# One layer of a hybrid decoder: 16 more tokens leave the dense u matmuls

## What was changed

The last 16 of the 48 gathered tokens also leave the u matmuls, which shrink to 240 columns, three per weight pair; the wide form (512 and 256 columns, halves summed on VectorE) is gone. For these 16 tokens GpSimd gathers u rows (16 gathers of 128 rows, 4 KB each) into two buffers, and VectorE takes dot products with replicated token rows from key 92 on. Two of these gathers are issued for each head of GpSimd's last scatter batch, one after every second scatter. 160 tokens are scattered (160 instructions instead of 192), and 48 are placed by one-hots, in 12 groups of 4 instead of 4 groups. The second token tile is scattered as one set of 4 instructions per head instead of two such sets; a head's set still waits until all earlier instructions of its set have landed.

```diff
-HT = 64
+UT = T - NSB
+HT = 32
-SETS = ((0, 0, 64, 8), (0, 64, 64, 8), (1, 0, 32, 4), (1, 32, 32, 4))
+SETS = ((0, 0, 64, 8), (0, 64, 64, 8), (1, 0, 32, 4))
+TILE_SETS = ((0, 1), (2,))
-HALVES = 0
-WEAVE = 92
-WIDE0 = 80
+WEAVE = 80
+LATE0 = 76
-ROUTE0 = 95
+ROUTE0 = 84
+RSTEP = 3
+HALVES_TO = 80
+XREP_KEY, DOT0 = 90, 92
+NUG = 2
...
+        def dot_key(c):
+            return DOT0 + 15 * c // 8
...
+            def u_rows(c):
+                if c == 0:
+                    pool.wait_ge(s_sbk, 64)
+                    pool.wait_ge(s_xg, 1)
+                if c >= NUG:
+                    pool.wait_ge(s_dot, c - NUG + 1)
+                nc.gpsimd.indirect_dma_start(out=ug[c % NUG][:], out_offset=None, in_=urow,
+                                             in_offset=bass.IndirectOffsetOnAxis(ap=idx_v[:, NDA + c:NDA + c + 1], axis=0)).then_inc(s_ug[c % NUG], 16)
...
-                    for k in (2 * t, 2 * t + 1):
+                    for k in TILE_SETS[t]:
                         nr = SETS[k][3]
                         if h:
                             pool.wait_ge(s_sca[k], 16 * nr * h)
                         for r in range(nr):
                             nc.gpsimd.indirect_dma_start(
                                 out=wmap, ...).then_inc(s_sca[k], 16)
+                            if b == len(BATCHES) - 1 and r % 2:
+                                u_rows((nr * (h - h0) + r) // 2)
+
+            for c in range(2 * (BATCHES[-1][2] - BATCHES[-1][1]), NDB):
+                u_rows(c)
...
+            act.wait_ge(s_dot, NDB)
+            nc.scalar.activation(aw_s[:, NDA:NSD], dots[:], ACT.Gelu).then_inc(s_dg, 1)
...
+            def u_dot(c):
+                dve.wait_ge(s_ug[c % NUG], 16 * (c // NUG + 1))
+                row = ug[c % NUG]
+                V.scalar_tensor_tensor(row[:], row[:], 1.0, xrep[:], ALU.mult, ALU.mult,
+                                       accum_out=dots[:, c:c + 1]).then_inc(s_dot, 1)
...
             for j in range(KEYS):
-                if j >= WIDE0:
-                    wide_sum(j)
...
+                if j == XREP_KEY:
+                    dve.wait_ge(s_xrb, 16 * (P // NSB + 1))
+                    V.tensor_tensor(xrep[:], xrep[:], ug0[:], ALU.mult).then_inc(s_xg, 1)
...
+                if dot < NDB and j == dot_key(dot):
+                    u_dot(dot)
+                    dot += 1
...
                 for c in range(DC):
-                    pe.matmul(dst, uh[:, c], xt[:, c, 0], start=(c == 0), stop=False)
-                    pe.matmul(dst, uh[:, c], xt[:, c, 1], start=False, stop=False)
-                    last = pe.matmul(dst, ul[:, c], xt[:, c, 0], start=False, stop=(c == DC - 1))
+                    pe.matmul(dst, uh[:, c], xt[:, c, 0, 0:UT], start=(c == 0), stop=False)
+                    pe.matmul(dst, uh[:, c], xt[:, c, 1, 0:UT], start=False, stop=False)
+                    last = pe.matmul(dst, ul[:, c], xt[:, c, 0, 0:UT], start=False, stop=(c == DC - 1))
```

More of the change, by code:

```diff
@@ L74 @@
 FMA0, NVG = 12, 3
-NZERO = 6
+NZERO = 5
 WBK = 2
 NWB = KEYS // WBK
-SETS = ((0, 0, 64, 8), (0, 64, 64, 8), (1, 0, 32, 4), (1, 32, 32, 4))
+SETS = ((0, 0, 64, 8), (0, 64, 64, 8), (1, 0, 32, 4))
+TILE_SETS = ((0, 1), (2,))
 BATCHES = ((0, 0, 1), (0, 1, 3), (0, 3, 5), (0, 5, PH), (1, 0, 3), (1, 3, PH))
@@ L81, with build @@
 PARTS0 = 14
-HALVES = 0
-WEAVE = 92
-WIDE0 = 80
+WEAVE = 80
+LATE0 = 76
 RUN = 7
 GAINS = 6
-ROUTE0 = 95
-def build(nc, x, mem, par, wa, wx, w, keys_t, u_t, v, wmap, adump, sgate, sidx, xres, out):
+ROUTE0 = 84
[3 more added lines that the diff above has]
+NUG = 2
+def build(nc, x, mem, par, wa, wx, w, keys_t, u_t, urow, v, g_row, wmap, adump, sgate, sidx, xres, xrows, out):
     ctx = ExitStack()
@@ L101, in build @@
         K = 1024
-        act_s = at("act_s", 0, [KEYS, NS])
+        act_s = at("act_s", 0, [KEYS, NSA])
+        xrep = at("xrep", 16 * K, [D])
+        ug0 = at("ug0", 20 * K, [D])
         act_w = at("act_w", 24 * K, [KEYS, DT])
@@ L132, in build @@
         zeros = at("zeros", m + 4 * K, [512])
-        oh_i = at("oh_i", m, [2, GRP, P])
-        oh_j = at("oh_j", m + 4 * K, [2, GRP, P])
+        oh_i = at("oh_i", m, [GRP, P])
+        oh_j = at("oh_j", m + 2 * K, [GRP, P])
+        ug1 = at("ug1", m + 4 * K, [D])
         m += 8 * K
         kt3 = at("kt3", m, [3, OT])
[L137 to L146, removed]
+        gate_s = at("gate_s", m + 576, [NSD])
+        idx_v = at("idx_v", m + 768, [NSD], U32)
+        idx_a = at("idx_a", m + 960, [NDA], U32)
+        late = at("late", m + 1152, [2, OT])
+        aw_s = at("aw_s", m + 1536, [NSD])
+        w_s = at("w_s", m + 1728, [NSD])
+        stage_g = at("stage_g", m + 1920, [PH * TOPK])
+        stage_i = at("stage_i", m + 2432, [PH * TOPK], U32)
+        wblk = at("wblk", m + 1920, [2, WBK, WT])
+        sel = at("sel", m + 4480, [NS])
+        dots = at("dots", m + 4672, [NDB])
         cand = at("cand", m, [256])
@@ L154, in build @@
         dest = at("dest", m + 3 * K + 512, [PH * TOPK])
-        m += 4 * K + 512
-        gate = at("gate", m, [WT]); m += 768
-        widx = at("widx", m, [WT], U32); m += 768
+        m += 4 * K + 640
+        gate = at("gate", m, [WT]); m += 640
+        widx = at("widx", m, [WT], U32); m += 640
         tcol = at("tcol", m, [8]); m += 32
@@ L232, in build @@
         s_fold, s_shift = sem("s_sparse_folded"), sem("s_sparse_shifted")
-        s_us = sem("s_u_halves_added")
         s_stg, s_sst, s_sbk, s_ix = (sem(n) for n in (
             "s_sparse_staged", "s_sparse_stored", "s_sparse_back", "s_sparse_index"))
-        s_ag = [sem(f"s_act_gathered{i}") for i in range(-(-NSD // ACTB))]
+        s_ag = [sem(f"s_act_gathered{i}") for i in range(NDA // ACTB)]
         s_vg = [sem(f"s_v_rows{i}") for i in range(NVG)]
+        s_ug = [sem(f"s_u_rows{i}") for i in range(NUG)]
+        s_xrd, s_xrb, s_dot, s_dg = (sem(n) for n in ("s_x_rows_stored", "s_x_rows_back", "s_u_dot", "s_dot_gelu"))
+        s_xg = sem("s_x_rows_gained")
         s_ysp = sem("s_y_sparse")
@@ L322, in placed, with group_at @@
         def placed(j):
-            return GRP * max(0, min(NGRP, (j - ROUTE0) // 2 + 1))
+            return GRP * max(0, min(NGRP, (j - ROUTE0) // RSTEP + 1))
+        def group_at(j):
+            g, rest = divmod(j - ROUTE0, RSTEP)
+            return g if rest == 0 and 0 <= g < NGRP else None
+        def dot_key(c):
+            return DOT0 + 15 * c // 8
+        ug = (ug0, ug1)
         block = ctx.enter_context(nc.Block())
@@ L358, in _ @@
                     sp.dma_start(keys[:], keys_t).then_inc(s_keys, 16)
+            sp.wait_ge(s_xs, 4 * TT)
+            sp.dma_start(xrows, xs[P - NSB:P, 1]).then_inc(s_xrd, 16)
             sp.wait_ge(s_pv, 8 + 4)
@@ L364, in _ @@
             sp.dma_start(xres, flat(xrt[:])).then_inc(s_xd, 16)
-            ad = adump.rearrange("(i j t) o -> i j (t o)", i=KEYS, t=NS)
+            ad = adump.rearrange("(i j t) o -> i j (t o)", i=KEYS, t=NSA)
             def dump(j0, j1):
@@ L379, in _ @@
                                          near[t0:t0 + nt, :].rearrange("t (r c) -> t r c", c=nc_)).then_inc(s_sst, 16)
-                if j == 96:
+                if j == XREP_KEY:
+                    sp.wait_ge(s_rt, TT * PH)
+                    sp.wait_ge(s_xrd, 16)
+                    for r in range(P // NSB):
+                        sp.dma_start(xrep[NSB * r:NSB * r + NSB], xrows).then_inc(s_xrb, 16)
+                    sp.dma_start(ug0[:], g_row.broadcast_to([P, D])).then_inc(s_xrb, 16)
+                if j == 93:
                     sp.wait_ge(s_sst, 64)
@@ L490, in act_rows @@
             def act_rows(c0, c1):
-                for c in range(c0, min(c1, NSD)):
+                for c in range(c0, min(c1, NDA)):
                     nc.gpsimd.indirect_dma_start(out=aw_s[:, c:c + 1], out_offset=None, in_=adump,
@@ L762, in gelu @@
             def gelu(j):
[L763 to L768, removed]
+                act.wait_ge(s_um, j + 1)
+                u = ubank(j)
                 n = placed(j)
@@ L774, in gelu @@
                     nc.scalar.activation(late[:, j % 2, 0:n], u[:, DT - n:DT], ACT.Gelu)
-                nc.scalar.activation(act_s[:, j], u[:, DT:T], ACT.Gelu).then_inc(s_ua, 1)
+                nc.scalar.activation(act_s[:, j], u[:, DT:UT], ACT.Gelu).then_inc(s_ua, 1)
             def onehots_j(g):
-                t0, slot = group_token(g) - HT, g % 2
-                if g >= 2:
-                    act.wait_ge(s_gm, g - 1)
+                t0 = group_token(g) - HT
+                if g:
+                    act.wait_ge(s_gm, g)
                 for k in range(GRP):
-                    last = nc.scalar.activation(oh_j[:, slot, k], iota[:], ACT.Square, scale=-1.0,
+                    last = nc.scalar.activation(oh_j[:, k], iota[:], ACT.Square, scale=-1.0,
                                                 bias=kt3[:, 1, t0 + k:t0 + k + 1])
@@ L785, in onehots_j @@
                 act.wait_ge(s_ojq, g + 1)
```

(80 more changed lines are left out.)

## The program it belongs to

```python
def peer_ffn(xn, w_q, sub_keys, u, v):
    ...                                   # routing: ids, gates (T, 8 * 16)
    def chunk(args):
        x_c, ids_c, g_c = args
        act = jax.nn.gelu(jnp.einsum('td,ted->te', x_c, u[ids_c]), approximate=False)
        return jnp.einsum('te,ted->td', g_c.astype(x_c.dtype) * act, v[ids_c])
    ...
# xn = rmsnorm(x, ln_ffn_g); peer_u, peer_v: (16384, 1024), float32
```

## The kernel as it stood

| what | value |
|---|---|
| device time, median of 3 (lowest to highest) | 971.55 us (971.28 to 972.2) |
| span of the profiled execution | 970.0 us |
| TensorE busy | 959.7 us, 99% |
| VectorE busy | 808.9 us, 83% |
| ScalarE busy | 542.7 us, 56% |
| GpSimd busy | 491.0 us, 51% |
| granted TensorE clock, mean | 1.000 |
| first u matmul, first wide u matmul pair (about), last u matmul | 281, 511, 650 us |

### Profiler output for the unedited kernel

The page is one execution under the profiler, slowest core; times in us unless marked ns, Lnnn a source line. Parts: engine busy times, 40 slices in busy tenths (PEclk is TensorE's granted clock), DMA queues, the critical chain, the costliest instruction groups (busy, mean ns, idle before and its releaser), DMA issues.

```text
span 970.0 us, 18017 instructions
## 1 busy us (share of the span) xinstructions
PE 959.7 (99%) x6807; PEld 918.2 (95%) x6807; DVE 808.9 (83%) x1575; ACT 542.7 (56%) x953; POOL 491.0 (51%) x315
## 2 busy tenths in 40 slices
PE   8999999999999999999999999999999999999997
PEld 8898799999999999999998888889999999999997
DVE  5988776456999999999988787768898899989987
ACT  7775456546555555554465565555555555555556
POOL 1001001001488888888888888827478882333310
PEclk9999999999999999999999999999999999999999
DMA  9699764534537787878778878878999999999992
GB/s 317 217 318 323 255 231 160 188 90 152 194 67 205 165 225 168 214 170 203 204 192 208 193 181 185 204 201 305 331 359 336 339 354 378 351 372 343 391 326 98
DMA packets 134265, 235.61 MB, mean 243 GB/s; under 512 B 38624, under 2 KB 87520, under 8 KB 133824
## 3 DMA queue, kind: packets, MB, share of 16 engines
q1 hardware_dynamic: 97552, 208.66, 64.2%
q0 software_dynamic: 36224, 25.70, 14.3%
q10 hardware_dynamic: 432, 0.57, 0.2%
HBM read 216.38 MB, written 17.97 MB: 242 GB/s over the span
## 4 chain that ended last, share of the span: by engine, by line
PE 54%; POOL 32%; issue 7%; DVE 3%; DMA 2%; ACT 1%; ACTq 0%; POOLq 0%; DVEq 0%
POOL wmap L478 32%; PE acc L1693 11%; PE bank L1693 11%; PE acc L1437 11%; PE bank L1694 5%; PE acc L1694 5%; PE acc L1419 4%; PE acc L1420 2%; PE acc L1423 1%; DVE wsp L891 1%; PE bank L1535 1%; DMA wblk<-wmap 1%; DMA wmap<-gate,widx 1%; PE bank L1390 1%; PE acc L1425 1%
## 5 line engine op out<-in xcount | busy, mean ns | idle before, releaser
L478 POOL DMA_INDIRECT wmap<-gate,widx x192 | 321.0, 1672 | 90.2 <-issue 59.4
L760 ACT ACTIVATE hl<-raw 128x1024 fp32r<-128x1024 f32 x192 | 202.8, 1058 | 86.9 <-PE bank L1659 41.6
L1142 DVE TENSOR_TENSOR hl<-raw,hl 128x1024 fp32r<-128x1024 f32 x99 | 120.9, 1221 | 24.9 <-ACT hl L760 24.6
L501 POOL DMA_INDIRECT vg<-v,idx_v x48 | 79.7, 1659 | 111.8 <-DVE acc_s L1283 90.8
L1626 PE MATMUL bank<-xt,hl 128*128 128x256 f32 x480 | 135.9, 283 | 0.0
L1627 PE MATMUL bank<-xt,hl 128*128 128x256 f32 x480 | 135.7, 283 | 0.0
L1628 PE MATMUL bank<-xt,hl 128*128 128x256 f32 x480 | 135.7, 283 | 0.0
L1149 DVE TENSOR_TENSOR hl<-raw,hl 128x512 fp32r<-128x512 f32 x186 | 119.4, 688 | 16.9 <-ACT hl L760 15.6
L1693 PE MATMUL bank<-whl,hl 128*128 128x416 f32 x380 | 121.0, 368 | 0.7 <-DVE acc L1291 0.7
L1693 PE MATMUL acc<-whl,hl 128*128 128x416 f32 x380 | 121.6, 370 | 0.1
L1658 PE MATMUL bank<-xt,hl 128*128 128x512 f32 x288 | 102.4, 399 | 0.0
(11 more groups left out here) (306 smaller groups left out, 2390.1 us busy)
## 6 DMA issues: line engine op xcount, KB each, us to landing
raw<-u_t SPq DMA_DIRECT2D x128, 512.0 KB, 4.6
raw<-v SPq DMA_DIRECT2D x128, 512.0 KB, 6.1
wmap<-zeros SPq DMA_DIRECT2D x6, 2048.0 KB, 11.6
wblk<-wmap SPq DMA_DIRECT2D x62, 192.0 KB, 6.3
wraw<-w_in SPq DMA_DIRECT2D x9, 1024.0 KB, 9.2
wraw<-w_pq SPq DMA_DIRECT2D x8, 1024.0 KB, 5.3
wraw<-w_ck SPq DMA_DIRECT2D x4, 1024.0 KB, 8.2
wraw<-w_cv SPq DMA_DIRECT2D x4, 1024.0 KB, 6.7
```

The source lines that it names most:

```text
L478: nc.gpsimd.indirect_dma_start(out=wmap, out_offset=bass.IndirectOffsetOnAxis(ap=set_ranks(widx, k)[:, h, r:r + 1], axis=0), in_=set_ranks ...
L760: nc.scalar.activation(eslot(k, 0, second), raw[:, k // 2, k % 2], ACT.Copy).then_inc(ready, 1)
L1142: V.tensor_tensor(eslot(k, 1, second), raw[:, k // 2, k % 2], eslot(k, 0, second).bitcast(F32), ALU.subtract).then_inc(ready, 1)
```

## Timing with the edit

Run time went up by 1.6%.

| kernel | device time, median (lowest to highest) | span of the profiled run | time of that run |
|---|---|---|---|
| before | 971.51 us (971.28 to 972.2) | 970.0 us | not listed |
| after | 987.06 us (984.4 to 989.37) | 986.0 us | 987.83 us |

The ratio of after to before is 1.0162, with a 95% interval of 1.0141 to 1.0183: the change makes the kernel 1.6% slower, by 15.6 us.

What follows compares the result with a forecast made beforehand. TensorE was taken to bound the u stage, its 7 us column gain cancelled by 7 us of one-hot groups; GpSimd's late u rows decide, about 10 us reaching TensorE: 971.5 plus 10 is 981.5 us, range 966 to 992.

Steps and rivals of the forecast that it cites:

- The wait between heads: GpSimd, second token tile: with one set, each head waits for the scatter just issued, 5.1 us until landing in the kernel before.
- When the rows come: GpSimd's second tile starts near 508 us, last batch near 545; first u rows land near 555, wanted by VectorE near 541.
- The tenth dot: VectorE's tenth dot product, due near 594 us, was forecast to come near 618 us.
- Heads with two gathers: GpSimd's heads that also issue two u gathers: about 14.5 us each, against 11.5 us for two dots on VectorE.
- How much of it reaches TensorE: VectorE works in order and prepares keys only four ahead, so about 10 us of the dots' lateness reaches TensorE.
- the change is worth nothing on TensorE alone: TensorE, u stage: about 7 us gained by fewer columns, 7 us lost to eight more one-hot groups.
- The columns: TensorE's u matmuls at 240 columns: 116 ns each, 2.78 us a key, gaining about 7 us in all.
- A one-hot group: TensorE's u stage: eight more one-hot groups at about 0.9 us each, costing 7 us.
- The way to the other side: No dot waits for rows and 240 columns run like 208 (113 ns): about 965 us; faster by over 0.2% given 0.24.

## Review

### Why the prediction was right, and what it had wrong

The change was forecast to cost 10 us (981.5 us, 966 to 992); it cost 15.6 us (987.06 us).

The main cause of the measured outcome: VectorE, which works in order, waited 19.5 us for u rows that GpSimd gathered late, and TensorE then stood 16.5 us for the one-hots behind the dots, and ran about 4.7 us slower after that at half clock. GpSimd was late because the second token tile now has one scatter set, so that each head waited for the scatter just issued. With those waits taken away (every odd head of that tile scattered into a second map that nobody reads, so its gates were left out) and every gather and dot kept, the kernel took 972.9 us; with the dots also starting four keys later, 968.0 us; with no gathers and dots at all, 966.1 us.

Point by point:

- **The wait between heads was right.** It was taken from the one place in the trace before where GpSimd waited for a scatter to land, 5.1 us. Measured were 5.4, 3.4 and 4.3 us in front of the first u gather. A head was put at 12.5 us and took 13.0, 10.6 and 11.9 us (from 516.6, 529.6 and 540.2 us to 552.1).
- **When the rows come was right within 6 us.** The second tile was to start at 508 us and started at 516.6; the last batch at 545, and it started at 552.1; the first rows at 555 us, and they came at 560.3. The start was misread from the kernel before, which starts that tile at 514.3 us: its last 64 scatters step in 1.90 us, not in the mean of 1.98. VectorE was to want the rows at 541 us and came at 547.6. The two errors have the same sign, so the lateness (14 us forecast, 12.7 measured) held partly by luck. The tenth dot was put at 618 us and ran at 617.0 us. Heads with two gathers took 12.5 us in the mean (552.1 to 602.3 us for four), not 14.5.
- **How much of it reaches TensorE was the mis-sized term.** The prediction said that VectorE prepares keys four ahead and that about 10 us get through. Measured: 16.5 us of stands and about 4.7 us of slow clock after them, 21 us. The low parts were made as far ahead as was said, up to key 96 when VectorE stopped in its step 92. But TensorE was already at key 94 then, so three keys were left, 8 us (547.6 to 555.8 us), and not four. What the prediction left out is the end of the stand. The low part of key 97 was there at 562.7 us, but TensorE stood 13.5 us, until 569.3: the one-hots of the group between keys 96 and 97 are made only two steps ahead and were behind the dots of keys 92 and 93 in VectorE's order. Without that group TensorE would have stood 6.8 us there and 2.8 us more for the low part of key 98, an estimate from these rows (562.7 - 555.8, and 568.1 less 562.7 and 24 matmuls of 112 ns) that no run tests. The clock was not in the sum at all: its granted value was 0.50 in the windows from 560 to 575 us.
- **That the change is worth nothing on TensorE alone was wrong, by 4 to 6 us.** The columns were put at 116 ns a matmul of 240. The trace after has 111.4 ns (449 in 50 us), as fast as the 208-column ones (111 to 113 ns), and 116 ns only up to 450 us, where TensorE is itself idle for 1.7 of 60 us; its list of waits names VectorE's low parts there, 5.2 us in six waits over the u stage. A one-hot group was put at 0.9 us and stepped in 0.81 us. So without any row to wait for the kernel gained 0.7% (ratio 0.9931, 0.9914 to 0.9948), 1.5 us of it after the u stage (965.9 - 648.0 is 317.9 us, against 319.4 before). The gain is what is left after a stand that the kernel before does not have, in front of the transposes at about 508 us (1.57 us in the kernel after, 2.03 us and a fall of the clock without gathers and dots). This gain and the larger stand are the two errors of the sum; they have opposite signs, which is why 10 us were forecast and 15.6 came.
- **The way to the other side** (no dot waits, 965 us) is what came about, at 968.0 us, once the head waits were gone and the dots began four keys later. Its 965 us did not follow from its own terms: 2.85 - 2.70 us in 80 keys and 2.81 - 2.70 us in 48 are 17 us, less 7 us for the one-hot groups, which gives about 961 us. TensorE did step as fast as that, but the waits for low parts (5.2 us) and the stand at the transposes were not in it.

On the columns, the Trainium skill says in "TensorE: Matmul & The Clock Gate", section "LDWEIGHTS (loading the stationary operand)", that a weight load takes its columns over 1.2 GHz and that rows do not matter. By that, 128 columns would take an estimated 107 ns. The trace agrees only in part: every matmul here has a weight load of its own, and 208 and 240 columns both step in 111 to 113 ns, while 256 step in 119; but the one-hot passes load 128 columns too and step in 0.10 us, below the estimate. No run separates the weight load from the matmul. On the clock, the same page of the Trainium skill says in "What's actually happening" that a gate lets through a share of the pulses by how busy the engine has lately been. The trace agrees: the granted clock was 0.50 in the windows from 560 to 575 us, during and after the stand of 13.5 us, and 0.99 in the window from 575 to 580 us, with work going on.

### What to carry to other kernels

When two alternating chains of dependent DMAs are merged into one, count the landing time once per link: the wait was hidden behind the other chain and is not any more, though there is less work. A gather that feeds an in-order engine should be placed by when its rows land, not by when they are wanted, and the engine's whole queue behind it counts; here TensorE was only three keys behind VectorE's low parts and used them up in 8 us, and the one-hots, made two keys ahead and behind the dots, kept it standing 6.6 us after the next low part was there (562.7 to 569.3 us). If the producer's pace per item is slower than the consumer's (13.2 against 11.5 us), a later start alone only moves the late item, as it did here; both the start and the pace have to fit.

### What the hardware showed that was not expected

- From 240 to 208 columns nothing is gained here, where each matmul loads new weights: 111 to 112 ns for 240 columns, 111 to 113 for 208, 119 for 256. A 128-column one-hot pass still steps in about 0.10 us (eight in 0.81 us).
- A short stand can lower the clock or not. In front of the same transposes (about 508 us) TensorE stood 1.57 us in the kernel after and its clock stayed at 1.00 in the windows that follow; in the kernel without gathers and dots it stood 2.03 us, and the clock was 0.50 in the window 511 to 513 us. The stand of 3.00 us at 602 us also was followed by a fall, to 0.59 and 0.55 in windows of 2 us.
- A landing is no constant. In the same place the first u rows came 4.5 us after their issue in the kernel after (555.8 to 560.3 us), and 6.5 us after it (544.4 to 550.9 us) where GpSimd did not wait between heads; the medians of all 16 gathers are 5.5 and 6.4 us. That the waits leave room in the queue is a reading, not something that was isolated.
